# A hybrid decoder step on eight cores: the order of the first loads and of VectorE's and GpSimd's first work, later outer products, paired output stores

## The chip, the cores and the metric

The kernel runs on all 8 NeuronCores of one Trainium2 chip. The metric is the device time in microseconds of one execution, of the slowest core. The cores run the same program on different data and do not talk to each other.

## The reference, cut to what matters

One layer of a decoder: a mixer (a short gated convolution beside a chunked linear recurrence, "mLSTM", with a running-maximum stabiliser), cross attention to a memory, a SwiGLU block and a last RMS norm. SEQ is 2048, D_MODEL 1024, 4 heads of 128, D_FF 2816. All data is float32.

```python
proj = rmsnorm(x, g_mix) @ w_in + b_in          # gb, gc, hc, q, k, v, o, gates
...
C_new = decay * C + einsum('bhs,bhsv,bhsd->bhvd', s, v, k)     # state carried along SEQ
...
hp = hp + mixer(rmsnorm(hp))
hp = hp + cross_attn(rmsnorm(hp, g_cross), pk, pv, w_xq, w_xo)
hp = hp + swiglu(rmsnorm(hp, g_ffn), w_gu, w_down)
y_prompt = rmsnorm(hp, g_final)
```

## The kernel before, in words

**Work and cores.** Each core owns 256 of the 2048 tokens (`OWN`), two tokens of halo and one decode token, so 258 columns (`W`). To get the mLSTM state ahead of its own tokens, each core first runs over 7 blocks of 256 tokens that precede it (`NPRE`; blocks that do not exist are masked), and computes only k, v and the gates there. Then it does its own block through all stages, with 129 weight pieces of 512 KB streamed in by `piece` (L368). Every product is made of three float32r matmuls from a split of each operand into a high and a low part: high x high, high x low, low x high.

**Who does what in the first stage.** SyncE's queue (SP) issues the loads. ScalarE makes the high parts: `x_high` (L1017, a 128x256 tile of x times the norm's gain) and `kv_high` (L980 to L987, a 128x1024 row block of the k and v weights). VectorE makes the low parts: `x_low` (L1318) and `kv_low` (L1312). GpSimd makes the sums of squares for the norm: `half_squares` (L455 to L462). x comes in halves of a block, 4 tiles or 512 KB each, in three buffers (`XH`); half j holds tiles of block j//2. A half is loaded into a buffer once VectorE (`xp_lo_done`) and GpSimd (`xp_sq`) have done with the half three before (L372 to L375). After half 3, GpSimd adds the squares of the core's own tokens (L471 to L476, 8 tiles, needs `x_own`), then goes on with halves 4, 5 and so on.

**The order of SP.** Tile 0 of x, two parts of weight block 0, the gate weights, weight block 1, tiles 1 to 3 of x in one transfer (L383, 384 KB), weight blocks 2 and 3, half 1, weight blocks 4 to 7 (each waits until VectorE has released a buffer), halves 2 and 3, the k/v bias, `x_own` (L394, 1040 KB), the selector, 4 weight pieces, halves 4 to 8.

**Block 0 on TensorE.** It goes weight block by weight block (k = 0 to 7) over six accumulators. For k below 3 (L634) it waits for each high and low part apart; from k = 3 on, `kv_tile` (L562 to L564) runs 18 matmuls for one k, after `xp_lo_done` and `w_lo_done`.

**Blocks 1 to 6 on TensorE.** Six groups i = 0 to 5 for each block c, 24 matmuls each. Before a group it waits until VectorE has emptied the bank (`kv_evac`). In between stand small steps of the recurrence, by a table of places: (c, 2i+1) is the middle of group i of block c, (c, 2i+2) its end. For block b these are `chain_sums`, `chain_turn` (L593), `chain_spread` (L597) and `outer` (L605, 8 matmuls, adds to the state). `block_squares(c)` (L581) stands at the end of group 0; it waits for GpSimd's count of halves (`xp_sq` at least 2c+2) and gives the norm's factor, without which `kv_out` (L1333 to L1336), VectorE's emptying of a bank, cannot start.

**VectorE in this stage.** After weight block 7 it makes the 8 low parts of block 1, then the 6 `kv_out` of block 0. In block c from 2 on: low parts of the next block, `exponents`, `kv_out(c,0)`, `weighted(c-1)` (L1387, L1388: the input of `outer`), `kv_out(c,1)`, `new_states(c-1)` (L1394, waits for `outer`), and then the forget gate's log and the other `kv_out`.

**The end.** The last residual (L1642), its square (L1286), a matmul that sums the squares (L966), the factor (L1043, L1050), then the eight output tiles `x = gained * r_row`: tiles 3 to 7 on VectorE (L1782), tiles 0 to 2 on GpSimd (L544). Five stores go out as tiles come ready: three on SP (L435), two on ScalarE's queue (L1291, L1293). The tiles lie in `x` with a pitch of 260 columns of which 258 are stored; `y` has 258 columns for a tile.

Of the kernel before, what the change touches and what calls it, by code (L numbers as in the profile page):

```python
# [15 lines left out]
ALU = mybir.AluOpType  # L16
# [4 lines left out]
P = 128  # L21
D = 1024
KT = D // P
# [4 lines left out]
HEADS = 4  # L28
# [28 lines left out]
POOL_Y = 3  # L57
# [83 lines left out]
def trunk(nc, x_pre, x_own, mem_x, w_kv, w_st, wg_d, cst_d, mats_d, sel_d, kvb_d, st_conv, st_c, st_n, st_m, kc_d, vc_d,  # L141
          y, o_fin, o_mk, o_mv):
    with ExitStack() as ctx:
# [3 lines left out]
        def sems(names):  # L147
            return [ctx.enter_context(nc.semaphore(n)) for n in names.split()]
# [101 lines left out]
        def cut(n):  # L250
# [34 lines left out]
        first_x, first_w, first_hi = sems("first_x first_w first_hi")  # L285
# [24 lines left out]
        gained_done, last_sq, y_pool, sel_ready, mrows_hi_done, mrows_lo_done = sems(  # L310
            "gained_done last_sq y_pool sel_ready mrows_hi_done mrows_lo_done")
# [5 lines left out]
        def after(eng, s, n):  # L317
            if n > 0:
                eng.wait_ge(s, n)

# [39 lines left out]
        def _(sp):  # L360
# [17 lines left out]
            sp.dma_start(x_raw[:, 0, 0], x_pre[0, :, 0:OWN]).then_inc(first_x, 16)  # L378
# [3 lines left out]
            kv_weights(1)  # L382
            sp.dma_start(x_raw[:, 0, 1:4].rearrange("p k c -> p (k c)"), x_pre[0, :, OWN:4 * OWN]).then_inc(xraw_loaded[0], 16)  # L383
            kv_weights(2)
            kv_weights(3)
# [7 lines left out]
            sp.dma_start(kv_bias[:], kvb_d.to_broadcast([P, D])).then_inc(kvb_loaded, 16)  # L393
            sp.dma_start(x[:], x_own).then_inc(own_loaded, 16)  # L394

            sp.dma_start(xt[0:HEADS].rearrange("p i c -> p (i c)")[:, 0:HEADS * P], sel_d).then_inc(sel_loaded, 16)
            for r in range(NR):
                piece(r)
            for j in range(4, 9):
                half(j)  # L400
# [32 lines left out]
            for m0, m1 in ((POOL_Y, POOL_Y + 1), (POOL_Y + 1, KT - 2), (KT - 2, KT)):  # L433
                sp.wait_ge(y_ready, m1 - POOL_Y)
                sp.dma_start(y[:, m0:m1], x[:, m0:m1, 2:WH]).then_inc(stored, 16)  # L435
            sp.wait_ge(stored, 16 * (3 + 3 + 2))

        @block.gpsimd
        def _(pool):
# [3 lines left out]
            def half_squares(j):  # L443

                b, second = j // 2, j % 2
                dst = acc[:, b % 2, 0:OWN]
                if j == 0:
                    pool.wait_ge(first_x, 16)
                pool.wait_ge(xraw_loaded[j % XH], 16 * (j // XH) + 16)
                src = x_raw[:, j % XH].rearrange("p k c -> p (k c)")  # L450
                after(pool, ss_done, b - 1)
                for i in range(2):
                    after(pool, xp_sq, j if i == 0 else 0)
                    st.settle()
                    st(pool.tensor_tensor(sq[:], src[:, i * 512:(i + 1) * 512], src[:, i * 512:(i + 1) * 512], ALU.mult))  # L455
                    st.settle()
                    if not second and i == 0:
                        st(pool.tensor_tensor(dst, sq[:, 0:OWN], sq[:, OWN:512], ALU.add))
                        continue
                    st(pool.tensor_tensor(sq[:, 0:OWN], sq[:, 0:OWN], sq[:, OWN:512], ALU.add))  # L460
                    st.settle()
                    ins = pool.tensor_tensor(dst, dst, sq[:, 0:OWN], ALU.add)  # L462
                    if i == 1:
                        ins.then_inc(xp_sq, 1)
                    else:
                        st(ins)
# [74 lines left out]
            pool.wait_ge(row_r, 5)  # L541
            pool.wait_ge(gained_done, POOL_Y)
            for m in range(POOL_Y):
                pool.tensor_tensor(x_own_cols[:, m, :], gained[:, m, :], r_row[:, 0:W], ALU.mult).then_inc(y_pool, 1)  # L544

        @block.tensor
        def _(pe):
# [97 lines left out]
            for b in range(NPRE):  # L645
                places = [(1, 2), (1, 5), (1, 7), (1, 9)] if b == 0 else [(1, 10), (1, 12), (2, 2), (2, 5)] if b == 1 else \
                         [(b, 7), (b, 9), (b, 11), (b + 1, 4)]
                for place, step in zip(places, (chain_sums, chain_turn, chain_spread, outer)):
                    steps.setdefault(place, []).append((step, b))
            for c in range(1, NPRE):  # L650
                for i in range(NG):
# [9 lines left out]
                    if i == 0:  # L661
                        block_squares(c)
# [306 lines left out]
        def _(act):  # L969
# [32 lines left out]
            def x_high(c, k):  # L1002
                i = KT * c + k
                j = i // 4
                if i == 0:
                    act.wait_ge(first_x, 16)
                else:
                    act.wait_ge(xraw_loaded[j % XH], 16 * (j // XH) + 16)
# [281 lines left out]
            act.wait_ge(y_pool, 1)  # L1290
            act.dma_start(y[:, 0:1], x[:, 0:1, 2:WH]).then_inc(stored, 16)  # L1291
            act.wait_ge(y_pool, POOL_Y)
            act.dma_start(y[:, 1:POOL_Y], x[:, 1:POOL_Y, 2:WH]).then_inc(stored, 16)  # L1293

        @block.vector
        def _(v):
# [134 lines left out]
            for c in range(1, NPRE):  # L1431
# [7 lines left out]

                for k in range(4):  # L1440
                    x_low(c + 1, k)
                if c == 1:
                    weights_log(0)
# [12 lines left out]
                else:  # L1456
# [4 lines left out]
                    new_states(c - 1)  # L1461
                    extra(0)
                    log_forget(c)
                    extra(1)
# [316 lines left out]
            for m in range(POOL_Y, KT):  # L1781
                v.tensor_tensor(x_own_cols[:, m, :], gained[:, m, :], r_row[:, 0:W], ALU.mult).then_inc(y_ready, 1)  # L1782
# [134 lines left out]
```

## Time and profile before

| | us |
|---|---|
| median of 3 runs | 649.56 (648.98 to 710.66) |
| the profiled execution, its own time | 649.68 |
| its longest span, core 1 | 647.4 |
| spans of the other cores | 644.6 to 647.1 |

The span is the time from a core's first instruction to its last. In the rows below, PE is TensorE's matmuls, PEld its weight loads, DVE is VectorE, ACT ScalarE, POOL GpSimd and SP SyncE; a name with q behind it is an engine's queue of DMA issues. A row of a timeline gives the start in us from the span's start, the duration in us, engine, line of the kernel, operation, output and inputs, shape, the count of instructions merged in the row, and in brackets the idle time before it and who ended it. A merged row's duration is that of the whole stretch.

### The profile page before, as it was taken

What the parts mean: (1) busy time and instruction counts of PE and PEld (TensorE: products, weight loads), DVE (VectorE), ACT (ScalarE), POOL (GpSimd) and SP (SyncE); (2) the same over time, 40 slices, a digit from 0 to 9 for tenths busy, and PEclk for the clock granted to TensorE, in tenths of its full rate; (3) what the DMA queues carried; (4) which work ended last, traced back from release to release, by engine and by line L of the source; (5) the groups of instructions that cost most, each with busy time, mean ns of one, the idle gap of its engine ahead of it and who ended that gap; (6) DMA issues with size and microseconds to landing.
All of it is one profiled execution on the core that took longest, in us unless ns stands there. A gap on an engine that the chain in (4) does not pass through costs nothing.

```text
span 646.8 us, 11449 instructions; the slowest of 8 cores (644.6 to 647.4 us)
## 1 busy us (share of the span) xinstructions
PE 621.6 (96%) x4611; PEld 604.9 (94%) x4611; DVE 405.0 (63%) x704; ACT 263.9 (41%) x460; POOL 232.0 (36%) x226
## 2 busy tenths in 40 slices
PE   7979999999999999999999999999999999999992
PEld 6869999999999999999999997899999999999991
DVE  4985675657644507988878776577555555565532
ACT  5520430212303414545546454445545454453341
POOL 3998705544100000000028920064543444433331
PEclk9979999999999999999999999999999999999997
DMA  7960134202000402544569564276765565566614
GB/s 248 262 229 33 34 98 131 66 1 65 2 1 2 131 1 67 160 148 134 165 197 293 188 203 151 77 198 184 208 192 178 181 193 170 190 193 201 198 63 65
DMA packets 25747, 88.96 MB, mean 138 GB/s; under 512 B 3676, under 2 KB 4956, under 8 KB 25056
## 3 DMA queue, kind: packets, MB, share of 16 engines
q1 hardware_dynamic: 25136, 87.79, 44.8%
q10 hardware_dynamic: 560, 0.46, 0.6%
q8 instruction: 36, 0.59, 0.4%
q14 instruction: 15, 0.12, 0.1%
HBM read 84.54 MB, written 3.69 MB: 136 GB/s over the span
## 4 chain that ended last, share of the span: by engine, by line
PE 92%; DVE 4%; DMA 1%; issue 1%; ACT 1%; SPq 0%; DVEq 0%
PE gb L550 60%; PE gb L562 7%; PE gb L563 7%; PE gb L564 7%; PE side L605 2%; DVE xp_lo L1318 1%; PE side L903 1%; DMA x_raw<-x_pre 1%; DVE sv L1387 1%; PE side L550 1%; DVE wkv_lo L1312 1%; PE side L793 0%; DVE x L1782 0%; PE side L581 0%; PE side L597 0%
## 5 line engine op out<-in xcount | busy, mean ns | idle before, releaser
L1303 DVE TENSOR_TENSOR w_lo<-w_raw,w_hi 128x1024 fp32r<-128x1024 f32 x129 | 167.9, 1308 | 12.7 <-ACT w_hi L994 12.3
L994 ACT ACTIVATE w_hi<-w_raw 128x1024 fp32r<-128x1024 f32 x129 | 136.2, 1058 | 93.2 <-PE gb L550 87.7
L550 PE MATMUL gb<-xn_hi,w_hi 128*128 128x258 f32 (+1 forms) x584 | 166.4, 285 | 0.0
L550 PE MATMUL gb<-xn_hi,w_lo 128*128 128x258 f32 (+1 forms) x584 | 165.9, 284 | 0.0
L550 PE MATMUL gb<-xn_lo,w_hi 128*128 128x258 f32 (+1 forms) x584 | 164.3, 281 | 0.0
L550 PEld LDWEIGHTS gb<-xn_lo,w_hi 128*128 128x128 f32 x584 | 110.1, 189 | 0.1
L550 PEld LDWEIGHTS gb<-xn_hi,w_hi 128*128 128x128 f32 x584 | 109.8, 188 | 0.1
L550 PEld LDWEIGHTS gb<-xn_hi,w_lo 128*128 128x128 f32 x584 | 109.9, 188 | 0.0
L562 PE MATMUL gb<-wkv_hi,xp_hi 128*128 128x352 f32 (+1 forms) x308 | 103.1, 335 | 6.1 <-DVE kvp L1336 4.6
L563 PE MATMUL gb<-wkv_hi,xp_lo 128*128 128x352 f32 (+1 forms) x308 | 99.7, 324 | 0.0
L564 PE MATMUL gb<-wkv_lo,xp_hi 128*128 128x352 f32 (+1 forms) x308 | 98.9, 321 | 0.0
L495 POOL TENSOR_TENSOR act_lo<-mixed,act_hi 128x258 fp32r<-128x258 f32 x8 | 6.8, 849 | 164.6 <-ACT act_hi L1157 164.6
L562 PEld LDWEIGHTS gb<-wkv_hi,xp_hi 128*128 128x128 f32 x308 | 58.9, 191 | 7.3 <-DVE kvp L1336 4.9
L563 PEld LDWEIGHTS gb<-wkv_hi,xp_lo 128*128 128x128 f32 x308 | 59.0, 191 | 0.0
L564 PEld LDWEIGHTS gb<-wkv_lo,xp_hi 128*128 128x128 f32 x308 | 58.9, 191 | 0.0
L536 POOL TENSOR_TENSOR hid<-gate,up 128x258 f32<-128x258 f32 x22 | 35.9, 1632 | 63.8 <-DVE up L1773 55.2
L455 POOL TENSOR_TENSOR sq<-x_raw 128x512 f32<-128x512 f32 x32 | 36.3, 1135 | 61.1 <-DMA x_raw<-x_pre 35.3
L1017 ACT ACTIVATE xp_hi<-x_raw,cst 128x256 fp32r<-128x256 f32 x64 | 29.6, 505 | 62.5 <-PE gb L564 57.0
L550 PE MATMUL gb<-h_hi,w_lo 128*128 128x258 f32 x176 | 49.8, 283 | 0.0
L550 PE MATMUL gb<-h_hi,w_hi 128*128 128x258 f32 x176 | 49.6, 282 | 0.0
L550 PE MATMUL gb<-h_lo,w_hi 128*128 128x258 f32 x176 | 49.5, 281 | 0.0
L1318 DVE SCALAR_TENSOR_TENSOR xp_lo<-x_raw,cst,xp_hi 128x256 fp32r<-128x256 f32 x64 | 38.5, 642 | 4.6 <-ACT xp_hi L1017 4.6
(291 smaller groups left out, 1208.4 us busy)
## 6 DMA issues: line engine op xcount, KB each, us to landing
w_raw<-w_st SPq DMA_DIRECT2D x129, 512.0 KB, 4.2
x_raw<-x_pre SPq DMA_DIRECT2D x13, 512.0 KB, 6.3
w_raw<-w_kv SPq DMA_DIRECT2D x7, 512.0 KB, 6.4
x<-x_own SPq DMA_DIRECT2D x1, 1040.0 KB, 12.9
x_raw<-mem_x SPq DMA_DIRECT2D x2, 512.0 KB, 3.7
k_cache<-kc_d SPq DMA_DIRECT2D x1, 1024.0 KB, 8.0
v_cache<-vc_d SPq DMA_DIRECT2D x1, 1024.0 KB, 10.9
o_mk<-mem_k SPq DMA_DIRECT2D x1, 1024.0 KB, 10.1
```

The source lines that it names most:

```text
L455: st(pool.tensor_tensor(sq[:], src[:, i * 512:(i + 1) * 512], src[:, i * 512:(i + 1) * 512], ALU.mult))
L495: pool.tensor_tensor(act_lo[:, k, :], mixed[:, k, :], act_hi[:, k, :].bitcast(F32), ALU.subtract).then_inc(act_lo_done, 1)
L536: pool.tensor_tensor(hid[:, f % 2, :], gate[:, f % 2, :], up[:, f % 2, :], ALU.mult).then_inc(hid_done, 1)
L550: mm = pe.matmul(out, a, b, start=first and i == 0, stop=last and i == len(pairs) - 1)
L562: pe.matmul(bank[:, 0:c1 - c0], hi, wkv_hi[:, k, c0:c1], start=k == 0, stop=False)
L563: pe.matmul(bank[:, 0:c1 - c0], lo, wkv_hi[:, k, c0:c1], start=False, stop=False)
L564: mm = pe.matmul(bank[:, 0:c2 - c0], hi, wkv_lo[:, k, c0:c2], start=False, stop=k == KT - 1)
L605: mm = pe.matmul(st_banks[h // 2][:, h % 2 * V1:h % 2 * V1 + V1], kvp[:, b % 2, t, h * P:(h + 1) * P], sv[:, t, h, :], start=t == 0, stop= ...
L994: act.activation(w_hi[:, r % NS, :], w_raw[:, i % NR, :], ACT.Copy).then_inc(w_hi_done, 1)
L1017: act.activation(xp_hi[:, slot_x(i), :], x_raw[:, j % XH, k % 4, :], ACT.Copy, scale=col(gain + k)).then_inc(xp_hi_done, 1)
L1303: v.tensor_tensor(w_lo[:, r % NS, :], w_raw[:, i % NR, :], w_hi[:, r % NS, :].bitcast(F32), ALU.subtract).then_inc(w_lo_done, 1)
L1318: v.scalar_tensor_tensor(out=xp_lo[:, slot_x(i), :], in0=x_raw[:, i // 4 % XH, k % 4, :], scalar=col(gain + k), in1=xp_hi[:, slot_x(i), :] ...
```

## The change

- First loads: tile 0 of x as before, then tile 1 ahead of weight block 1, tile 2 ahead of block 2, tile 3 ahead of block 3, each a transfer of 128 KB with a semaphore of its own.
- Halves 4 and 5 are issued ahead of `x_own`; the selector ahead of them.
- GpSimd starts half 2 only after VectorE has made all 8 low parts of block 1 (`xp_lo_done` 16).
- `block_squares(1)` moves from the end of group 0 to the end of group 2 of block 1; those of the other blocks stay.
- `outer(b)` moves one place later: for b = 1 from (2,5) to (2,6), for b from 2 to 5 from (b+1,4) to (b+1,5); that of block 0 stays at (1,9).
- On VectorE `weights_log(0)` goes ahead of the first four low parts of block 2, and `new_states(c-1)` behind the log of the forget gate.
- The output: VectorE alone makes four pairs of tiles, in place in `gained`, whose pitch is 258; four stores of two tiles each, by turns on SP and on ScalarE's queue. GpSimd has no part in it.

```diff
-            sp.dma_start(x_raw[:, 0, 0], x_pre[0, :, 0:OWN]).then_inc(first_x, 16)
+            def first_tile(k):
+                sp.dma_start(x_raw[:, 0, k], x_pre[0, :, k * OWN:(k + 1) * OWN]).then_inc(first_x[k], 16)
+            first_tile(0)
...
-            kv_weights(1)
-            sp.dma_start(x_raw[:, 0, 1:4].rearrange("p k c -> p (k c)"), x_pre[0, :, OWN:4 * OWN]).then_inc(xraw_loaded[0], 16)
-            kv_weights(2)
-            kv_weights(3)
+            for k in range(1, 4):
+                first_tile(k)
+                kv_weights(k)
...
             sp.dma_start(kv_bias[:], kvb_d.to_broadcast([P, D])).then_inc(kvb_loaded, 16)
+            sp.dma_start(xt[0:HEADS].rearrange("p i c -> p (i c)")[:, 0:HEADS * P], sel_d).then_inc(sel_loaded, 16)
+            half(4)
+            half(5)
             sp.dma_start(x[:], x_own).then_inc(own_loaded, 16)
-            sp.dma_start(xt[0:HEADS].rearrange("p i c -> p (i c)")[:, 0:HEADS * P], sel_d).then_inc(sel_loaded, 16)
             for r in range(NR):
                 piece(r)
-            for j in range(4, 9):
+            for j in range(6, 9):
                 half(j)
...
                 if j == 0:
-                    pool.wait_ge(first_x, 16)
-                pool.wait_ge(xraw_loaded[j % XH], 16 * (j // XH) + 16)
+                    for k in range(4):
+                        pool.wait_ge(first_x[k], 16)
+                else:
+                    half_loaded(pool, j)
+                if j == 2:
+                    pool.wait_ge(xp_lo_done, 2 * KT)
...
-                places = [(1, 2), (1, 5), (1, 7), (1, 9)] if b == 0 else [(1, 10), (1, 12), (2, 2), (2, 5)] if b == 1 else \
-                         [(b, 7), (b, 9), (b, 11), (b + 1, 4)]
+                places = [(1, 2), (1, 5), (1, 7), (1, 9)] if b == 0 else [(1, 10), (1, 12), (2, 2), (2, 6)] if b == 1 else \
+                         [(b, 7), (b, 9), (b, 11), (b + 1, 5)]
...
-                    if i == 0:
+                    if i == (2 if c == 1 else 0):
                         block_squares(c)
...
+                if c == 1:
+                    weights_log(0)
                 for k in range(4):
                     x_low(c + 1, k)
                 if c == 1:
-                    weights_log(0)
                     maxima(0)
...
                     kv_out(c, 1)
-                    new_states(c - 1)
                     extra(0)
                     log_forget(c)
+                    new_states(c - 1)
                     extra(1)
...
-            for m in range(POOL_Y, KT):
-                v.tensor_tensor(x_own_cols[:, m, :], gained[:, m, :], r_row[:, 0:W], ALU.mult).then_inc(y_ready, 1)
+            for i in range(PAIRS):
+                two_tiles = gained[:, 2 * i:2 * i + 2, :]
+                v.tensor_tensor(two_tiles, two_tiles, r_row[:, 0:W].rearrange("p (o c) -> p o c", o=1).to_broadcast([P, 2, W]), ALU.mult).then_inc(y_ready, 1)
...
-            for m0, m1 in ((POOL_Y, POOL_Y + 1), (POOL_Y + 1, KT - 2), (KT - 2, KT)):
-                sp.wait_ge(y_ready, m1 - POOL_Y)
-                sp.dma_start(y[:, m0:m1], x[:, m0:m1, 2:WH]).then_inc(stored, 16)
+            for i in range(0, PAIRS, 2):
+                sp.wait_ge(y_ready, i + 1)
+                sp.dma_start(y[:, 2 * i:2 * i + 2], gained[:, 2 * i:2 * i + 2, :]).then_inc(stored, 16)
...
-            act.wait_ge(y_pool, 1)
-            act.dma_start(y[:, 0:1], x[:, 0:1, 2:WH]).then_inc(stored, 16)
-            act.wait_ge(y_pool, POOL_Y)
-            act.dma_start(y[:, 1:POOL_Y], x[:, 1:POOL_Y, 2:WH]).then_inc(stored, 16)
+            for i in range(1, PAIRS, 2):
+                act.wait_ge(y_ready, i + 1)
+                act.dma_start(y[:, 2 * i:2 * i + 2], gained[:, 2 * i:2 * i + 2, :]).then_inc(stored, 16)
...
-            pool.wait_ge(row_r, 5)
-            pool.wait_ge(gained_done, POOL_Y)
-            for m in range(POOL_Y):
-                pool.tensor_tensor(x_own_cols[:, m, :], gained[:, m, :], r_row[:, 0:W], ALU.mult).then_inc(y_pool, 1)
```

`half_loaded(eng, j)`, new, waits for half j as before; half 0 has its four own semaphores. GpSimd's and SP's program order is otherwise as before.

## Rows read from the trace of the kernel before

**Rows 1.** The page: busy times of the engines, and the DMA packets by size.

```profile
PE 621.6 (96%) x4611; PEld 604.9 (94%) x4611; DVE 405.0 (63%) x704; ACT 263.9 (41%) x460; POOL 232.0 (36%) x226
...
DMA packets 25747, 88.96 MB, mean 138 GB/s; under 512 B 3676, under 2 KB 4956, under 8 KB 25056
```

**Rows 2.** Span and mean granted clock of core 7, from the view of all cores.

```profile
core 7: 645.7 us, clock 0.991
```

**Rows 3.** Waits of TensorE, core 1: us in total, times, longest.

```profile
PE side L605 <- DVE sv L1388: 2.1, 3, 0.9
```

**Rows 4.** Waits of TensorE, core 7.

```profile
PE side L605 <- DVE sv L1388: 4.0, 5, 1.0
```

**Rows 5.** Timeline of TensorE, core 1: start of k = 3, start of block 1, squares of block 2.

```profile
19.52 0.39 PE L562 MATMUL gb<-wkv_hi,xp_hi 128*128 128x336 f32 x1 [1.46 <-DVE wkv_lo L1312]
...
39.02 0.65 PE L562 MATMUL gb<-wkv_hi,xp_hi 128*128 128x336 f32 x1 [4.64 <-DVE kvp L1336]
...
72.59 0.50 PE L581 MATMUL side<-mats,acc 128*128 128x1 f32 x4
```

**Rows 6.** The same of core 7.

```profile
19.98 0.39 PE L562 MATMUL gb<-wkv_hi,xp_hi 128*128 128x336 f32 x1 [1.45 <-DVE wkv_lo L1312]
...
37.64 0.42 PE L562 MATMUL gb<-wkv_hi,xp_hi 128*128 128x336 f32 x1 [2.79 <-DVE kvp L1336]
...
69.15 0.50 PE L581 MATMUL side<-mats,acc 128*128 128x1 f32 x4
```

**Rows 7.** Windows, cores 1 and 7: busy by engine, granted clock, DMA share, GB/s.

```profile
39.10:43.00 3.90, 3.90 (x14) 3.90 (x15) 3.83 (x11) 2.59 (x8) 3.51 (x6) 0.50 0.90 320
...
39.10:43.00 3.90, 3.90 (x30) 3.90 (x29) 2.80 (x6) 1.22 (x4) 3.51 (x7) 1.00 0.91 326
```

**Rows 8.** Timeline of VectorE, core 1.

```profile
6.97 1.22 DVE L1312 TENSOR_TENSOR wkv_lo<-w_raw,wkv_hi 128x1024 fp32r<-128x1024 f32 x1
...
17.32 2.06 DVE L1312 TENSOR_TENSOR wkv_lo<-w_raw,wkv_hi 128x1024 fp32r<-128x1024 f32 x1
...
30.45 7.66 DVE L1318 SCALAR_TENSOR_TENSOR xp_lo<-x_raw,cst,xp_hi 128x256 fp32r<-128x256 f32 x8
...
96.26 1.66 DVE L1318 SCALAR_TENSOR_TENSOR xp_lo<-x_raw,cst,xp_hi 128x256 fp32r<-128x256 f32 x4
```

**Rows 9.** Timeline of GpSimd, core 1.

```profile
10.64 1.04 POOL L455 TENSOR_TENSOR sq<-x_raw 128x512 f32<-128x512 f32 x1 [9.80 <-DMA x_raw<-x_pre]
...
23.80 1.61 POOL L462 TENSOR_TENSOR acc<-acc,sq 128x256 f32<-128x256 f32 x1
...
37.79 0.80 POOL L471 TENSOR_TENSOR r_tmp<-x 128x260 f32<-128x260 f32 x1
...
49.69 1.04 POOL L455 TENSOR_TENSOR sq<-x_raw 128x512 f32<-128x512 f32 x1
...
59.55 1.07 POOL L462 TENSOR_TENSOR acc<-acc,sq 128x256 f32<-128x256 f32 x1
...
69.52 2.33 POOL L460 TENSOR_TENSOR sq<-sq 128x256 f32<-128x256 f32 x1
```

**Rows 10.** Timeline of ScalarE, core 1: waits for tile 1 of x and for weight block 5.

```profile
10.53 0.51 ACT L1017 ACTIVATE xp_hi<-x_raw,cst 128x256 fp32r<-128x256 f32 x1 [3.74 <-DMA x_raw<-x_pre]
...
19.20 1.06 ACT L987 ACTIVATE wkv_hi<-w_raw 128x1024 fp32r<-128x1024 f32 x1 [1.00 <-DMA w_raw<-w_kv]
```

**Rows 11.** Timeline of core 1: a VectorE product with a broadcast operand, and the end.

```profile
101.38 1.28 DVE L1387 TENSOR_TENSOR sv<-kvp,small 128x512 f32<-128x512 f32 x2
...
636.45 3.29 DVE L1782 TENSOR_TENSOR x<-gained,r_row 128x258 f32<-128x258 f32 x5 [2.21 <-ACT r_row L1050]
...
636.90 3.24 SPq L435 DMA_DIRECT2D y<-x  x3
```

**Rows 12.** A window near the end of core 1 (columns as in rows 7).

```profile
637.50:646.50 9.00, 0.00 (x0) 0.00 (x0) 2.24 (x4) 0.00 (x0) 1.62 (x2) 0.59 0.77 117
```

**Rows 13.** Issues of DMAs, core 1: KB each, us from issue to landing.

```profile
o_mv<-mem_v SPq DMA_DIRECT2D x1, 1024.0 KB, 8.9
```

More of the change, by code:

```diff
@@ L56 @@
 XH = 3
-POOL_Y = 3
+PAIRS = KT // 2
 WARM = 9
@@ L284, in trunk @@
             "cst_loaded mats_loaded sel_loaded wg_loaded kvb_loaded own_loaded dec_loaded cache_loaded")
-        first_x, first_w, first_hi = sems("first_x first_w first_hi")
+        first_w, first_hi = sems("first_w first_hi")
+        first_x = ring("first_x", 4)
         raw_loaded = ring("raw_loaded", NR)
@@ L309, in trunk @@
         fin_ready, = sems("fin_ready")
-        gained_done, last_sq, y_pool, sel_ready, mrows_hi_done, mrows_lo_done = sems(
-            "gained_done last_sq y_pool sel_ready mrows_hi_done mrows_lo_done")
+        gained_done, last_sq, sel_ready, mrows_hi_done, mrows_lo_done = sems(
+            "gained_done last_sq sel_ready mrows_hi_done mrows_lo_done")
         zeros_ready, mk_hi_done, mk_lo_done, xq_hi_done, xq_lo_done, kq_done, pv_dec_done, sd_done, dmax_done, dexp_done, dp_done, dpt_done, dpt_copied = sems("zeros_ready mk_hi_done mk_lo_done xq_hi_done xq_lo_done kq_done pv_dec_done sd_done dmax_done dexp_done dp_done dpt_done dpt_copied")
@@ L319, in after, with half_loaded @@
                 eng.wait_ge(s, n)
+        def half_loaded(eng, j):
+            eng.wait_ge(xraw_loaded[j % XH], 16 * (j // XH) + (16 if j % XH else 0))
         def unit_done(eng, u):
@@ L432, in _ @@
                     sp.dma_start(o_mv, mem_v[:]).then_inc(stored, 16)
-            for m0, m1 in ((POOL_Y, POOL_Y + 1), (POOL_Y + 1, KT - 2), (KT - 2, KT)):
-                sp.wait_ge(y_ready, m1 - POOL_Y)
-                sp.dma_start(y[:, m0:m1], x[:, m0:m1, 2:WH]).then_inc(stored, 16)
-            sp.wait_ge(stored, 16 * (3 + 3 + 2))
+            for i in range(0, PAIRS, 2):
+                sp.wait_ge(y_ready, i + 1)
+                sp.dma_start(y[:, 2 * i:2 * i + 2], gained[:, 2 * i:2 * i + 2, :]).then_inc(stored, 16)
+            sp.wait_ge(stored, 16 * (3 + PAIRS))
         @block.gpsimd
@@ L1004, in x_high @@
                 j = i // 4
-                if i == 0:
-                    act.wait_ge(first_x, 16)
+                if i < 4:
+                    act.wait_ge(first_x[i], 16)
                 else:
-                    act.wait_ge(xraw_loaded[j % XH], 16 * (j // XH) + 16)
+                    half_loaded(act, j)
                 if i >= XS:
```

## The prediction

> **What bounds the kernel now.** I read the page first: TensorE is busy 96% of the span [rows 1], so only its idle stretches and its slow stretches can be won, and whatever comes behind its last matmul. The spans of the cores come next. They lie within 2.8 us of each other, and since the slowest counts I follow two kinds: core 1 (the slowest) and core 7 [rows 2]. The waits of TensorE then say where it stands still. For `weighted`, ahead of `outer`, it waits 2.1 us in three on core 1 [rows 3] and 4.0 us in five on core 7 [rows 4]. The largest single wait stands before block 1, for the first `kv_out` of block 0: 4.6 us on core 1 [rows 5], 2.8 on core 7, which also waits 1.5 us ahead of k = 3 for the low part of a weight block, as core 1 does [rows 5, 6]. The windows show a second price of that wait: after 4.6 us of idleness core 1's granted clock is 0.50 (1.2 of 2.4 GHz), and 14 matmuls ran in a stretch where core 7, after 2.8 us, kept 1.00 and ran 30 [rows 7]. From the start of block 1 to the squares of block 2 core 1 needs 33.6 us, core 7 31.5 [rows 5, 6].
>
> The wait before block 1 has its cause on VectorE. It makes eight low parts in 7.66 us, where four take 1.66 us without GpSimd beside them, and a `kv_low` in 2.06 us against 1.22 [rows 8]. GpSimd works on squares the whole time from 10.64 us [rows 9]. So VectorE is nearly twice as slow beside GpSimd's two-input operations, and TensorE waits for it.
>
> **Part 1, the first loads.** Now tile 1 comes with tiles 2 and 3, at 10.53 us [rows 10], behind 1568 KB of the queue (128 + 352 + 160 + 32 + 512 + 384). In the new order weight block 1 is complete after 1312 KB. The queue moves about 320 GB/s when full [rows 7], so block 1 is there 256 KB or 0.8 us earlier, and tile 1 earlier still. ScalarE's high part no longer waits for the tile, so VectorE does the pair of k = 1 some 1.4 us earlier, and without GpSimd beside it, as tile 3 now lands at 2080 KB, 512 KB or 1.6 us later: GpSimd starts at about 12.2 us instead of 10.64. The pairs of k = 1 to 3 together I count 1.1 us shorter for the late start of GpSimd. The low part of weight block 3, which ends at 19.4 us now [rows 8], then ends at 19.4 - 1.4 - 1.1 = 16.9 on core 1. Weight block 5 waits on its DMA [rows 10] and its place in the queue is the same, so of the loads behind it little is won. On TensorE k = 3 then starts at about 16.9 us on core 1, and on core 7 at 18.5, where its earlier matmuls end (19.98 less the wait of 1.45 [rows 6]). From k = 3 to the end of block 0 core 7 needs 14.9 us (19.98 to 37.64 less 2.79 [rows 6]): block 0 ends at 31.8 on core 1 and 33.4 on core 7.
>
> **Part 2, GpSimd held back.** GpSimd's halves 0 and 1 take 14.8 us (10.64 to 25.41 [rows 9]) and now run to about 27. Then it waits until VectorE has made the eighth low part of block 1. Between the low part of weight block 3 and the first low part of block 1 lie 11.1 us now (19.38 to 30.45 [rows 8]); less 0.8 us for the last `kv_low`, that puts the eight at 16.9 + 10.3 = 27.2. At 0.415 us each (1.66 / 4) they end at 30.5; I take 31.0. The first `kv_out` ends 0.9 us later at 31.9, so block 1 starts on core 1 at 32.0 instead of 39.02, and on core 7 at 33.4 instead of 37.64. The wait of 4.6 or 2.8 us goes, and the slow clock after it. At the clock of core 7, 31.5 us later, TensorE would stand at the squares of block 2: at 63.5 us on core 1 and 64.9 on core 7.
>
> **What is late next.** The squares of block 2 need GpSimd's half 5. Now there is room: half 5 ends at 60.62 and TensorE comes at 72.59 [rows 5, 9]. After the change GpSimd starts half 2 at 31.1. Two halves take 10.9 us (49.69 to 60.62 [rows 9]), so halves 2 and 3 end at 42.0, well ahead of the squares of block 1, which two places later are due at 32.0 + 12 = 44. `x_own` is now queued behind half 5, and half 5's issue waits for half 2 of the same buffer (about 35.7). From there 512 + 1040 KB at 320 GB/s take 4.9 us, and some 2 us of issue and landing: about 43. The core's own squares take 11.9 us (37.79 to 49.69 [rows 9]) and end at 54.9; halves 4 and 5 take 10.9 more. The second group of low parts of block 2 falls in half 5, and one such collision costs GpSimd 1.5 us (2.33 against 0.80 for an operation of that size [rows 9]). Half 5 ends at 67.3, the squares of block 2 run at 67.4. TensorE thus waits 3.9 us there on core 1 and 2.5 on core 7, and a part of what part 2 won is given back. Behind SP's wait for half 2 stand `x_own`, four weight pieces (needed in block 2) and halves 6 to 8 (block 3 on): they have tens of microseconds. Moved squares of block 1 delay its first `kv_out` by two groups, and that bank is needed only two groups after; I count it at nothing, bounds 0 to +0.5.
>
> **Part 3, `outer` later.** A group takes about 4 us and the waits ahead of `outer` are at most 1.0 us [rows 3, 4], so one place (half a group) hides them. The one of block 0 keeps its place. Won: 1.8 us on core 1 (2.1 less 0.3 in block 1), 3.1 on core 7 (4.0 less 0.9). `new_states` waits later, with the log of the forget gate now ahead of it and nothing urgent behind; bounds 0 and the whole 2.1 or 4.0.
>
> **Part 4, the end.** VectorE's five tiles run 3.29 us beside GpSimd's three. Alone, a 128x512 product with a broadcast operand takes 0.64 us (1.28 for two), so four pairs take 2.6 us [rows 11]: the last is ready 0.7 us earlier, the first 0.3 later. The stores drain for some 9 us at 117 GB/s [rows 12], and the span ends at 647.4 when the last has landed. The packets grow from 1032 to 2064 bytes (the 1280 between 512 B and 2 KB [rows 1] are the 1024 of `y`, 128 of the first tile and 128 of a part of weight block 0). The nearest row is the store of `mem_v`, 1024 KB in 8 KB rows, landed in 8.9 us beside loads [rows 13], where the five of `y` take 10.5 us from the first issue at 636.90 [rows 11] to the end: 1.6 us less. I take -1.5, the nearest row. Bounds: +0.3 (the same drain, begun 0.3 later) and -3.7 (the drain keeps up, and the last pair, issued at 639.1, lands 4.6 us later, about half of what the 1024 KB need).
>
> The Trainium skill weighs in here (DMA: Bandwidth & Descriptors, Specifications): transfers of 512 B or more reach line rate. By that rule 1032 B rows are long enough already and the drain would not shorten; the sum would end at 643.2 instead of 641.7. The drain at 117 GB/s, far below the 320 of the loads, neither proves nor excludes it.
>
> **The sum.** Core 1: 67.4 + (647.4 - 72.59) - 1.8 - 1.5 = 638.9. Core 7: 67.4 + (645.7 - 69.15) - 3.1 - 1.5 = 639.4. The profiled execution took 649.68, 2.3 us more than its span, and stands 0.1 above the median of 649.56. So 639.4 + 2.3 = **641.7 us**, 7.9 us or 1.2% below the median.
>
> **Rivals.**
> - *GpSimd is in time* (0.25). If halves 2 to 5 meet VectorE less or `x_own` lands before half 3 ends, TensorE passes block 2's squares without a wait. Then core 7 decides: 64.9 instead of 67.4, so 639.2 us. For it: from half 2 to half 5 GpSimd's chain is 37 operations long, and less than 0.1 us on each is all it takes. Against: `x_own` cannot be issued before half 2 is done.
> - *The drain stays* (0.08). HBM writes, not the count of packets, set it: the last term is 0.0, and the time 643.2.
> - *The clock falls again* (0.09). TensorE's new wait of 2.5 to 3.9 us lies between one that left the clock alone (2.8, core 7) and one that halved it (4.6, core 1) [rows 7]. 33.6 - 31.5 = 2.1 us more: 643.8.
> - *Slower than before* (0.03). The same chain of GpSimd's at its contended price. A sum of squares beside VectorE's low parts costs up to 1.5 us more, as in [rows 9]; if 6 of the operations between half 2 and half 5 pay it beyond the one counted, 9 us, the gain of 7.9 is gone (650.7), and with 14 it is 662.7. VectorE's work there is mostly `kv_out` out of the accumulators, beside which GpSimd kept its pace, so this needs the low parts of blocks 2 and 3 to fall almost wholly into it.
> - *All goes well* (0.13): GpSimd in time, a drain that keeps up and the loads 1 us better than counted: 639.2 - 2.2 - 1.0 = 636.0.
>
> The forecast itself has 0.42, with a range of its own of 640 to 643.5.
>
> **Chances and range.** A measurement of this kernel tells about 2% from no change, 13 us. Faster by more (below 636.6) needs the last rival: 0.13. Slower by more (above 662.6) is half of the fourth, rounded up: 0.02. The rest, 0.85, lies within 2%. The range from 636.4 to 645.5 takes in the bounds of the end and of the clock, and leaves out the slower rival and the best of the last one.
>
> **What would show it.** Right: no wait of TensorE for `kvp` before block 1, which starts at 32 to 34 us at full clock; eight low parts of block 1 in under 4 us; GpSimd idle from about 27 to 31; TensorE waiting 2 to 4 us at L581 in block 2 for GpSimd; no waits at L605 from block 2 on; 640 packets between 512 B and 2 KB; the last store landing 9.5 us after the factor, not 11. Wrong: low parts that still take 0.9 us with GpSimd silent, a wait for the squares of block 1, or block 1 starting above 36 us.

## The result, and the profile after

The changed kernel takes 643.45 us (median of 4 runs) where the kernel before took 650.09 beside it; the ratio is 0.9898, with a 95% interval from 0.9884 to 0.9912. That is 1.0% faster, inside the 2% that a measurement of this kernel tells from no change. The forecast was 641.7 us, in a range of 636.4 to 645.5. The total came out near it, but several steps behind it were off, and that they nearly cancel is luck. One of the four times of the changed kernel and one each of e3, e7 and e9 fell in a slower state that any kernel here shows at times; the medians count them, the ratios leave them out.

The profiled execution took 643.11 us. Its spans, from the view of all cores (core 2 is the slowest, core 4 the fastest):

```profile
core 2: 640.0 us, clock 0.991
...
core 4: 635.1 us, clock 0.994
...
core 7: 639.7 us, clock 0.990
```

The page answers to [rows 1]. TensorE's share is 97% now, and of the packets between 512 B and 2 KB, 640 are left (4332 less 3692), as forecast:

```profile
PE 621.3 (97%) x4611; PEld 604.7 (94%) x4611; DVE 404.6 (63%) x703; ACT 263.7 (41%) x460; POOL 230.5 (36%) x223
...
DMA packets 25508, 88.98 MB, mean 139 GB/s; under 512 B 3692, under 2 KB 4332, under 8 KB 24816
```

TensorE's timeline on core 7 is the counterpart of [rows 6]. The first three rows are k = 3, the start of block 1 and the squares of block 2; the last two show matmuls behind those squares and a little later:

```profile
18.18 0.39 PE L570 MATMUL gb<-wkv_hi,xp_hi 128*128 128x336 f32 x1 [1.37 <-DVE wkv_lo L1319]
...
32.97 0.42 PE L570 MATMUL gb<-wkv_hi,xp_hi 128*128 128x336 f32 x1
...
69.98 1.01 PE L589 MATMUL side<-mats,acc 128*128 128x1 f32 x4 [5.85 <-POOL acc L474]
...
72.43 0.48 PE L570 MATMUL gb<-wkv_hi,xp_hi 128*128 128x336 f32 x1
...
75.19 0.31 PE L570 MATMUL gb<-wkv_hi,xp_hi 128*128 128x336 f32 x1
```

Block 1 starts at 32.97 us with no wait, where it started at 37.64 after 2.79 us of idleness. But 31 us later TensorE stands 5.85 us for GpSimd, and the squares of block 2 run at 69.98, later than the 69.15 of before: the whole early gain is given back there. The wait also costs clock, as the windows of core 2 show (columns as in [rows 7]; its squares ran at 70.10). Block 1 ran at a granted clock of 1.00. Behind the wait 14 matmuls ran in 3.8 us at a granted clock of 0.50, then 27 at 1.00:

```profile
35.00:55.00 20.00, 19.97 (x132) 19.09 (x131) 14.09 (x34) 2.63 (x10) 15.16 (x20) 1.00 0.73 212
71.20:75.00 3.80, 3.80 (x14) 3.78 (x15) 3.20 (x10) 1.58 (x4) 3.49 (x5) 0.50 0.41 134
75.20:79.00 3.80, 3.80 (x27) 3.80 (x26) 3.52 (x6) 1.31 (x4) 3.33 (x5) 1.00 0.00 0
```

Why GpSimd is late stands in three timelines of core 2. VectorE first (to compare with [rows 8]):

```profile
16.26 2.06 DVE L1319 TENSOR_TENSOR wkv_lo<-w_raw,wkv_hi 128x1024 fp32r<-128x1024 f32 x1
...
29.09 3.25 DVE L1325 SCALAR_TENSOR_TENSOR xp_lo<-x_raw,cst,xp_hi 128x256 fp32r<-128x256 f32 x8
```

The eight low parts take 3.25 us beside an idle GpSimd, instead of 7.66. GpSimd's timeline (to compare with [rows 9]):

```profile
13.27 1.09 POOL L467 TENSOR_TENSOR sq<-x_raw 128x512 f32<-128x512 f32 x1 [12.43 <-DMA x_raw<-x_pre]
...
32.47 1.04 POOL L467 TENSOR_TENSOR sq<-x_raw 128x512 f32<-128x512 f32 x1 [4.38 <-DVE xp_lo L1325]
...
46.26 0.62 POOL L483 TENSOR_TENSOR r_tmp<-x 128x260 f32<-128x260 f32 x1 [3.37 <-DMA x<-x_own]
...
61.33 2.12 POOL L472 TENSOR_TENSOR sq<-sq 128x256 f32<-128x256 f32 x1
...
69.32 0.72 POOL L474 TENSOR_TENSOR acc<-acc,sq 128x256 f32<-128x256 f32 x1
```

It stands twice: 4.38 us in the new hold, and 3.37 us for `x_own`. SP's queue says why the second one:

```profile
28.16 9.32 SPq L380 DMA_DIRECT2D x_raw<-x_pre  x2
37.53 0.43 SPq L404 DMA_DIRECT2D x<-x_own  x1
38.02 3.04 SPq L373 DMA_DIRECT2D w_raw<-w_st  x4
```

SP stands 9 us ahead of the issue of half 5 until half 2 is squared. `x_own` needs no buffer of the halves; it is issued at 37.53 only because it is queued behind, and from there it needs 8.7 us beside half 5 and four weight pieces, as the list of issues says (KB, us from issue to landing):

```profile
x<-x_own SPq DMA_DIRECT2D x1, 1040.0 KB, 8.7
```

The end of core 2, as in [rows 11]: four pairs in 2.51 us, four stores from two queues.

```profile
633.23 2.51 DVE L1791 TENSOR_TENSOR gained<-gained,r_row 128x516 f32<-128x516 f32 x4 [2.20 <-ACT r_row L1058]
...
633.95 1.55 SPq L443 DMA_DIRECT2D y<-gained  x2
...
634.56 1.55 ACTq L1300 DMA_DIRECT2D y<-gained  x2
```

```profile
635.00:636.00 1.00, 0.00 (x0) 0.00 (x0) 0.74 (x2) 0.00 (x0) 0.00 (x0) 0.50 1.01 376
636.00:637.00 1.00, 0.00 (x0) 0.00 (x0) 0.00 (x0) 0.00 (x0) 0.00 (x0) 0.50 1.06 297
637.00:638.00 1.00, 0.00 (x0) 0.00 (x0) 0.00 (x0) 0.00 (x0) 0.00 (x0) 0.50 0.99 254
```

These three windows of core 2, of 1 us each from the middle of the drain, show 254 to 376 GB/s. The 117 of [rows 12] are no counterpart, as they are a mean over 9 us with the drain's thin ends; a like mean stands below, with e6. From the start of the last products (the factor is ready then) to the span's end core 2 needs 640.0 - 633.23 = 6.8 us, where core 1 of the kernel before needed 647.4 - 636.45 = 10.95.

### The profile page after: what moved, and what is told of

It reads as the page before. It is cut to its first block, busy times and chain, and to the rows that moved or that the text cites. A ratio compares the mean times of both kernels' runs of the same rounds, so it can differ in the third digit from the quotient of the medians.

```text
span 639.8 us, 11447 instructions; the slowest of 8 cores (635.1 to 640.0 us)
## 1 busy us (share of the span) xinstructions
PE 620.4 (97%) x4611; PEld 603.9 (94%) x4611; DVE 404.9 (63%) x703; ACT 263.0 (41%) x460; POOL 231.2 (36%) x223
## 2 busy tenths in 40 slices
DMA packets 25507, 88.96 MB, mean 139 GB/s; under 512 B 3692, under 2 KB 4332, under 8 KB 24816
## 3 DMA queue, kind: packets, MB, share of 16 engines
q1 hardware_dynamic: 25024, 87.66, 46.2%
## 4 chain that ended last, share of the span: by engine, by line
PE 88%; POOL 3%; DMA 1%; DVE 0%; issue 0%; ACT 0%; DVEq 0%; SPq 0%; POOLq 0%
PE gb L558 61%; PE gb L570 6%; PE gb L571 6%; PE gb L572 6%; PE side L613 2%; DMA x<-x_own 1%; PE side L911 1%; PE side L558 1%; POOL r_tmp L488 1%; POOL sq L486 1%; POOL sq L467 1%; POOL sq L472 1%; PE side L589 0%; PE side L801 0%; POOL acc L474 0%
## 5 line engine op out<-in xcount | busy, mean ns | idle before, releaser
L486 POOL TENSOR_TENSOR sq<-x 128x258 f32<-128x258 f32 (+1 forms) x27 | 23.9, 886 | 37.8 <-DVE x L1650 36.4
```

The lines of the kernel that those rows point to most:

```text
L486: st(pool.tensor_tensor(sq[:, 0:n], a, a, ALU.mult))
```

## The experiments

Times are medians; the ratio is to the kernel before on the same chip, with its 95% interval. The changed kernel stands at 0.9898.

| run | what differs | us | ratio |
|---|---|---|---|
| e1 | `x_own` issued early | 638.77 | 0.9831 [0.9814, 0.9848] |
| e2 | squares of block 2 later | 638.24 | 0.9828 [0.9800, 0.9857] |
| e3 | both | 637.03 | 0.9800 [0.9778, 0.9822] |
| e4 | no hold of GpSimd | 641.44 | 0.9875 [0.9856, 0.9895] |
| e5 | the old end | 647.35 | 0.9959 [0.9943, 0.9976] |
| e6 | stores of 1032-byte pieces | 647.67 | 0.9959 [0.9943, 0.9974] |
| e7 | e3, `outer` early | 642.68 | 0.9878 [0.9856, 0.9899] |
| e8 | e3, old order of the first loads | 635.73 | 0.9780 [0.9762, 0.9797] |
| e9 | `outer` early | 647.24 | 0.9965 [0.9953, 0.9978] |
| e10 | old order of the first loads | 642.22 | 0.9888 [0.9875, 0.9902] |
| e11 | e3, no hold of GpSimd | 642.75 | 0.9898 [0.9885, 0.9912] |

**The wait at the squares of block 2 (e1 to e3).** The first run moves one line:

```diff
             sp.dma_start(kv_bias[:], kvb_d.to_broadcast([P, D])).then_inc(kvb_loaded, 16)
+            sp.dma_start(x[:], x_own).then_inc(own_loaded, 16)
             sp.dma_start(xt[0:HEADS]...
             half(4)
             half(5)
-            sp.dma_start(x[:], x_own).then_inc(own_loaded, 16)
```

> The changed kernel with one line moved: the load of x_own is issued ahead of halves 4 and 5 again, as in the kernel before. Theory (the load's place in the queue starts GpSimd late): in the changed kernel GpSimd stands 3.4 us for x_own before its own squares on core 2 (to 46.26 us). Loaded early, x_own is there when half 3 ends (42.9), the own squares start 3.4 us earlier, half 5 ends near 66.7 instead of 70.04 and TensorE waits about 2.5 us instead of 5.9 for the squares of block 2; a wait this short left the clock at 1.00 on core 7 of the kernel before, so the 1.6 us of slow clock go too: 643.1 - 3.4 - 1.6 = 638.1 us, ratio to the kernel before about 0.982. Rival (GpSimd's operations, run beside VectorE, set the end of half 5 and absorb an earlier start): the wait stays above 5 us and the time within 1 us of 643.1. Second rival: halves 4 and 5, now loaded behind x_own, arrive late and the idle time of GpSimd moves there.

SP issues it at 19.91 us on core 2, GpSimd has no wait for it any more, and the own squares start at 42.11. TensorE's wait is 2.17 us:

```profile
65.97 0.61 PE L589 MATMUL side<-mats,acc 128*128 128x1 f32 x4 [2.17 <-POOL acc L474]
...
68.22 0.48 PE L570 MATMUL gb<-wkv_hi,xp_hi 128*128 128x336 f32 x1
```

638.77 us against the 638.1 expected: the theory holds, and its rivals (a chain that absorbs the earlier start, a wait moved to halves 4 and 5) don't. One part of the expectation is wrong: the clock did fall after 2.17 us of waiting (matmuls of 0.48 us on core 2). It fell on seven cores; core 6 kept 1.00 after a wait of the same length.

The second run leaves GpSimd alone and asks later for its result:

```diff
-                    if i == (2 if c == 1 else 0):
+                    if i == (2 if c == 1 else 1 if c == 2 else 0):
                         block_squares(c)
```

> The changed kernel with the squares of block 2 one group later on TensorE (behind group 1 of the block instead of group 0; block 1 has them behind group 2 already). Nothing on GpSimd changes. Theory (nothing else needs those squares so early; TensorE merely stands in order): a group takes about 4.1 us, so the wait of 5.9 us falls to about 1.8, and with it the slow clock behind it (1.6 us): 643.1 - 4.1 - 1.6 = 637.4 us, ratio to the kernel before about 0.981. Rival (the chain behind the squares is the true end: ScalarE's scale, the first kv_out of block 2, weighted, outer two groups on): the wait comes back at outer of block 1 or at the bank of group 4 in place of the one removed, and the time stays within 1 us of 643.1.

The waits at the squares are 0.2 to 2.7 us by core (the view of waits, core 0, and core 1 below it):

```profile
PE side L589 <- POOL acc L474: 2.7, 1, 2.7
```

```profile
PE side L613 <- DVE sv L1395: 0.3, 1, 0.3
PE side L589 <- POOL acc L474: 0.2, 1, 0.2
```

638.24 us where 637.4 was expected. What came back is 0.3 us at `outer` and 0.7 in `chain_turn` (L601), on some of the cores. So little behind the squares was urgent: one group more of room was to be had for almost nothing.

> Both edits at once: x_own ahead of halves 4 and 5, and the squares of block 2 one group later. If each edit is worth what the theory says (3.4 us of GpSimd's start, 4.1 us of TensorE's order), together 7.5 us they cover the wait of 5.9 us with 1.6 us to spare: no wait of TensorE for GpSimd in block 2, no slow clock behind it, 643.1 - 5.9 - 1.6 = 635.6 us, ratio to the kernel before 0.978. If the wait only moves to outer of block 1 or to the accumulator banks, 638 or more.

With both edits no core waits for GpSimd in block 2, and the windows show full clock. This is the stretch from 60 to 86 us on core 2, with the two edits and, below, in the changed kernel:

```profile
60.00:86.00 26.00, 24.88 (x164) 24.00 (x163) 21.13 (x42) 6.27 (x15) 23.53 (x23) 1.00 0.33 100
```

```profile
60.00:86.00 26.00, 20.12 (x121) 19.75 (x121) 18.52 (x35) 5.24 (x12) 23.59 (x24) 0.87 0.19 61
```

The gain is less than expected, 637.03 where 635.6 stood: small waits of 0.7 and 0.8 us (for VectorE, in `chain_turn` and at `outer`) take a part of it.

**The hold of GpSimd (e4, e11).** The same two lines go from the changed kernel (e4) and from the version with both edits (e11):

```diff
-                if j == 2:
-                    pool.wait_ge(xp_lo_done, 2 * KT)
```

> The changed kernel without GpSimd's wait for the sixteenth low part ahead of half 2, so that halves 2 and 3 run beside VectorE's eight low parts of block 1, as in the kernel before; all other edits stay. Theory (VectorE is nearly twice as slow beside GpSimd, and the hold only moves the loss): the eight low parts take about 7.5 us again instead of 3.25, block 1 starts 3 to 4 us later after a wait of TensorE for the first kv_out (2.8 to 4 us), and in exchange GpSimd is about 4 us earlier, so that TensorE's wait at the squares of block 2 falls from 5.9 to about 0 to 1 us. 643.1 + 4 - 5.5 - 1.6 (slow clock) = 640 us, up to 642 where the clock falls before block 1 instead: no slower than with the hold, ratio 0.985 to 0.988. Rival (the hold earns its 4 us and the later wait has other causes, x_own and the chain of GpSimd): 647 us, ratio 0.995.

VectorE's eight low parts take 7.97 us again on core 2, and TensorE waits 4.65 us ahead of block 1, with the clock down behind it; in block 2 it doesn't wait for GpSimd. The two timelines:

```profile
28.79 7.97 DVE L1323 SCALAR_TENSOR_TENSOR xp_lo<-x_raw,cst,xp_hi 128x256 fp32r<-128x256 f32 x8
```

```profile
37.66 0.65 PE L568 MATMUL gb<-wkv_hi,xp_hi 128*128 128x336 f32 x1 [4.65 <-DVE kvp L1341]
38.11 0.48 PE L569 MATMUL gb<-wkv_hi,xp_lo 128*128 128x336 f32 x1
```

641.44 us, as the theory had it (640 to 642): in the changed kernel the hold is worth nothing; its removal rather saves some 2 us, though the intervals of the two ratios still touch.

> The version with both edits (x_own ahead of halves 4 and 5, squares of block 2 one group later) without GpSimd's wait ahead of half 2. With the two edits TensorE has no wait at the squares of block 2 that could give the hold's gain back. Theory (the hold is worth the wait before block 1 wherever nothing behind it absorbs the gain): a wait of 4.6 us for the first kv_out of block 0 returns, with 1 to 2 us of slow clock behind it on most cores: 637.0 + 4.6 + 1.0 = 642.6 us, ratio to the kernel before 0.988 to 0.990. Rival (the hold is worth nothing by itself, as its removal from the changed kernel suggests): within 1.5 us of 637.0.

642.75 us against 637.03 with the hold: here it is worth 5.7 us. The same edit wins some 6 us or nothing at all, by whether what it puts off is asked for at once behind it.

**The end (e5, e6).** In e5 the old end is put back whole (three tiles by GpSimd, five by VectorE, five stores out of `x`). In e6 only the place of the products changes, and with it the size of a piece in SBUF:

```diff
-                sp.dma_start(y[:, 2 * i:2 * i + 2], gained[:, 2 * i:2 * i + 2, :]).then_inc(stored, 16)
+                sp.dma_start(y[:, 2 * i:2 * i + 2], x[:, 2 * i:2 * i + 2, 2:WH]).then_inc(stored, 16)
...
-                v.tensor_tensor(two_tiles, two_tiles, ...
+                v.tensor_tensor(x_own_cols[:, 2 * i:2 * i + 2, :], two_tiles, ...
```

> The changed kernel with the output's end of the kernel before: five tiles multiplied by VectorE and three by GpSimd into x (pitch 260), stored by five DMAs. All earlier edits stay. From the two traces the new end is about 4.3 us shorter (6.8 us from the factor to the last landing against 11.0 to 11.3): 643.1 + 4.3 = 647.4 us, ratio to the kernel before about 0.996. Rival, the size in the prediction: 1.5 us, so 644.6 us, ratio 0.992, and the rest of the difference between the traces belongs to something else.

> The changed kernel with the same four pairs on VectorE and the same four stores on the same two queues, but the product goes to x, whose tiles lie 260 floats apart, and the stores read it there: a store of two tiles then has two pieces of 1032 bytes for each partition instead of one of 2064. Theory (the size of the packets sets the drain: 1024 packets of 1032 bytes took 6.5 to 8.5 us before, 512 of 2064 take 2.9 to 3.8 now): 3 to 5 us longer, 646 to 648 us, the drain again near 117 GB/s. Rival (GpSimd's part, the split on two queues and the earlier issues made the end shorter, not the packets): within 1 us of 643.1. A strided write on VectorE may cost up to 0.3 us under both.

Both end at a ratio of 0.9959, some 4 us above the changed kernel. VectorE's four pairs still take 2.51 us in e6, the queues and the issues are the same, and yet the drain of core 7 runs at 121 GB/s, against 176 on core 2 of the changed kernel over a like stretch from the first issue to the end:

```profile
635.50:644.20 8.70, 0.00 (x0) 0.00 (x0) 2.00 (x4) 0.00 (x0) 0.00 (x0) 0.64 0.66 121
```

```profile
634.00:640.00 6.00, 0.00 (x0) 0.00 (x0) 1.74 (x3) 0.00 (x0) 0.00 (x0) 0.58 0.57 176
```

From the factor to the end the mean over the eight cores is 11.1 us in the kernel before, 10.1 in e5, 9.3 in e6 and 6.5 in the changed kernel. The profiles thus put 2.8 us on the size of the packets and 0.8 on the rest; the times alone don't part e5 from e6. That e6 nevertheless takes some 4 us more has a reason in the cores that count: the slowest of e6, core 4, needs 10.7 us for its end, the slowest of the changed kernel, core 2, needs 6.8. Core by core the median store on SP lands 3.6 to 6.5 us after its issue in e6 and 2.3 to 3.4 in the changed kernel; core 7 of e6, and core 2 of the changed kernel below it:

```profile
y<-x SPq DMA_DIRECT2D x2, 258.0 KB, 5.5
```

```profile
y<-gained SPq DMA_DIRECT2D x2, 258.0 KB, 3.4
```

With the size of a piece e6 also changes where the stores read: `x`, whose tiles begin two columns into their rows, for `gained`. No run parts the two.

By the rule weighed ahead of the result (the Trainium skill, DMA: Bandwidth & Descriptors, Specifications) stores of 512 B or more reach line rate. It doesn't hold for these stores: 1032 and 2064 bytes are both above it, and the ends differ by 2.8 us on 1032 KB.

**`outer` one place later (e7, e9).** The old place, and `new_states` back ahead of the forget gate's log:

```diff
-                places = ... (2, 2), (2, 6)] if b == 1 else [(b, 7), (b, 9), (b, 11), (b + 1, 5)]
+                places = ... (2, 2), (2, 5)] if b == 1 else [(b, 7), (b, 9), (b, 11), (b + 1, 4)]
```

> The version with both edits (x_own ahead of halves 4 and 5, squares of block 2 one group later), and outer one place earlier again, as in the kernel before, with new_states ahead of the forget gate's log. Theory: the waits ahead of outer from block 2 on come back at the size they had, 0.7 to 1.0 us in each block, 1.8 to 3.1 us in all: 637.0 + 2.5 = 639.5 us, ratio to the kernel before 0.983 to 0.985. Rival (those waits were a copy of other delays that are gone, or the bank waits take their place): within 1 us of 637.0.

It costs 5.7 us (5.1 by the ratios), more than expected, but this run doesn't answer the question cleanly: the largest of its waits, 2.34 us in block 2, comes from the squares that e3 had moved there (`weighted` of block 1 stands behind the first `kv_out` of block 2). Core 2:

```profile
73.17 3.55 PE L613 MATMUL side<-sv,kvp 128*128 128x129 f32 x16 [2.34 <-DVE sv L1395]
```

> The changed kernel with outer one place earlier again and new_states ahead of the forget gate's log, nothing else undone; the clean form of the run e7_outer_early, in which a part of the waits (2.3 us of 4.5, in block 2) came from the squares that were moved there. Theory: about three waits of 0.7 to 1.0 us come back in blocks 3 to 5 and, in block 2, one set by the wait for the squares: 643.1 + 2.5 = 645.6 us (644.9 to 646.2), ratio to the kernel before about 0.9935. Rival (in the changed kernel they are covered by TensorE's wait for the squares): they lie behind that wait, so it cannot cover them; if the time stays within 0.7 us of 643.1 the waits before were not on the path.

Undone in the changed kernel alone, the waits at `outer` are 1.8 to 3.0 us by core, the size they were expected to have (core 2):

```profile
PE side L613 <- DVE sv L1395: 3.0, 4, 0.9
PE gb L570 <- DVE wkv_lo L1319: 1.1, 1, 1.1
PE side L974 <- ACT xt L1294: 0.5, 1, 0.5
PE side L596 <- DVE small L1353: 0.3, 1, 0.3
```

The time is 647.24 us, 3.8 more than the changed kernel where 2.5 was expected. Most of the difference is that a wait costs more than the idle time in its row. The squares of blocks 4 and 5 on core 7 show it, in the kernel before and, below, in the changed kernel:

```profile
123.71 0.50 PE L581 MATMUL side<-mats,acc 128*128 128x1 f32 x4
...
150.87 0.50 PE L581 MATMUL side<-mats,acc 128*128 128x1 f32 x4
```

```profile
124.83 0.50 PE L589 MATMUL side<-mats,acc 128*128 128x1 f32 x4
...
150.80 0.50 PE L589 MATMUL side<-mats,acc 128*128 128x1 f32 x4
```

A block with one wait of 0.92 us ahead of `outer` takes 27.16 us, a block without one 25.97: 1.19 us less. In e9 such blocks take 27.15 to 27.17 again, and the one block there that has `outer` early but no wait (block 3 on core 5) takes 25.96, so the price hangs on the wait. The stretch from the squares of block 3 to those of block 6 is 2.4 to 3.5 us longer by core than in the changed kernel, where the idle time adds up to 1.8 to 2.7. The wait at L596, in `chain_sums`, adds 0.2 to 0.7 us. In the profiled execution cores 0 and 3 also waited 7.4 us at the squares of block 2 instead of 5.9; that lies ahead of the edit's waits, so it need not belong to the edit, and I leave that part open.

**The first loads (e8, e10).** Weight block 1 ahead of tiles 1 to 3 again, in the version with both edits (e8) and in the changed kernel alone (e10):

```diff
+            kv_weights(1)
             for k in range(1, 4):
                 first_tile(k)
-                kv_weights(k)
+            kv_weights(2)
+            kv_weights(3)
```

> The version with both edits, and the first loads in the old order: weight block 1, then tiles 1 to 3 (three loads, each with its semaphore), then weight blocks 2 and 3. Theory of the prediction (tile 1 late behind weight block 1, and GpSimd 1.6 us earlier beside VectorE): the low part of weight block 3 ends 1.5 to 2.5 us later, k = 3 starts at 19.5 to 20.4 us instead of 18.3, and block 1 as much later: 637.0 + 1.6 = 638.6 us, ratio 0.982. Rival (VectorE's work up to the eight low parts sets the start of block 1, and GpSimd ends its two halves earlier in exchange): k = 3 later, but the eight low parts begin within 0.5 us of 29 us as in both kernels, and the time within 0.7 us of 637.0.

> The changed kernel with the first loads in the old order (weight block 1, tiles 1 to 3 one by one, weight blocks 2 and 3), nothing else undone. Theory from the run e8_loads_old (the order buys k = 3 on TensorE, but the eight low parts of block 1 begin no earlier, as GpSimd's first two halves then run longer beside VectorE): no loss, 642 to 643.5 us, ratio 0.988 to 0.990. Rival, the prediction's part 1 (VectorE 1.4 us earlier and 1.1 us less beside GpSimd): 1.0 to 2.5 us slower, 644.1 to 645.6.

Neither loses anything: 635.73 us in e8 (637.03 without) and 642.22 in e10 (643.45 without), each within or at the edge of the other's interval. On core 0 of e10, k = 3 starts at 19.72 us (18.47 in the changed kernel), but the eight low parts begin at 29.32 (29.09):

```profile
29.32 3.25 DVE L1327 SCALAR_TENSOR_TENSOR xp_lo<-x_raw,cst,xp_hi 128x256 fp32r<-128x256 f32 x8
```

GpSimd starts at 12.01 us there instead of 13.33, ends its first two halves earlier in exchange, and stands 5.92 us in the hold instead of 4.38. VectorE then makes its last pair of block 0 without GpSimd beside it. The order buys speed at k = 1 to 3 and pays for it at k = 7. Version e8 is the fastest of all, 2.2% below the kernel before and ahead of the changed kernel (the intervals of the ratios, 0.9762 to 0.9797 and 0.9884 to 0.9912, don't meet).

Two parts of the change have no run of their own: `block_squares(1)` two groups later, and `weights_log(0)` ahead of the first low parts of block 2.

## Why the prediction was right, and where it was wrong

On core 7 the predicted span was 639.4 us and the measured one 639.7. By terms: the squares of block 2 ran at 69.98 instead of 67.4 (+2.6); from there to the factor the kernel won 2.1 us (633.97 - 69.15 = 564.8 before, 632.70 - 69.98 = 562.7 after) where the waits at `outer` alone were counted with 3.1 (+1.0); the end won 11.7 - 7.0 = 4.7 instead of 1.5 (-3.2). Together +0.4. The +1.0 is itself made of two: behind the squares of block 2 the slow clock, counted with nothing, costs 2.1 us (the 15th matmul starts 5.06 us after them instead of 2.96), and `outer` won some 4.2 us instead of 3.1. The slowest core's span was 640.0, and 3.1 us lay outside it instead of 2.3.

- **Block 1 at 32 to 34 us, full clock, no wait for `kvp`, low parts under 4 us: right.** 32.97 on core 7, 33.25 on core 2, and 3.25 us. The reason was right as well: with the hold taken out the low parts took 7.97 us and the wait was back (e4). The rule in the Trainium skill (SBUF — State Buffer, SBUF: two separate sides) is that a VectorE operation with two inputs in SBUF and a GpSimd operation reading there hold shared ports in turn, each for a whole instruction. The trace agrees: 1.00 us for a low part beside GpSimd and 0.41 without.
- **Part 1, the first loads: wrong in what it is worth.** The low part of weight block 3 was put at 16.9 us on core 1; it ended there at 18.1, and at 18.3 on core 2 (16.26 + 2.06). The pair of k = 1 did come earlier, but the 1.1 us counted for the late start of GpSimd were lost again: VectorE, now faster, stood 1.13 and 1.34 us on core 1 for ScalarE's high parts of weight blocks 1 and 2, and ScalarE stood for those blocks' loads. The second of the two waits:

```profile
13.47 1.75 DVE L1319 TENSOR_TENSOR wkv_lo<-w_raw,wkv_hi 128x1024 fp32r<-128x1024 f32 x1 [1.34 <-ACT wkv_hi L995]
```

And the step "that puts the eight at 27.2" carried the lead on to the eight low parts, while halves 0 and 1, begun later, ran beside VectorE until 28.1 on core 2: they began at 29.09 there, and at 28.86 on core 1. The old order gives the same time (e8, e10).
- **The squares of block 2 become the bound, for GpSimd's half 5: right in place and cause, wrong in size.** 5.85 us on core 7 where 2.5 was written. The term that failed is "about 43" for `x_own`: it landed at 46.2. GpSimd started half 2 at 32.5 instead of 31.1, so SP got to `x_own` later; and from the end of half 2 (37.1) to the landing, half 5 and `x_own` took 9.1 us instead of the 7 that were counted, with four weight pieces queued right behind them. From there the chain was as counted (46.26 to 70.04, 23.8 us; predicted 43 to 67.3, 24.3). With `x_own` issued early the wait is 2.2 us (e1). That the wait sets the time is shown by e1 to e3, which take away 4.7, 5.2 and 6.4 us.
- **The clock: the rival (0.09) came true.** The forecast took a wait of 2.5 to 3.9 us to leave the clock alone, between rows with 2.8 and 4.6. The wait was longer, and 14 matmuls ran at 0.50. But the length of the wait was a poor guide: in e1 the clock also fell after 2.17 us, on seven cores of eight. And the row with 2.8 was read from core 7 alone. In the same execution of the kernel before core 0 waited as long, 2.78 us, and its clock fell (core 2 likewise; core 4 kept it):

```profile
37.84 0.42 PE L562 MATMUL gb<-wkv_hi,xp_hi 128*128 128x336 f32 x1 [2.78 <-DVE kvp L1336]
```

```profile
38.50:41.50 3.00, 3.00 (x13) 3.00 (x12) 2.96 (x7) 0.90 (x3) 2.77 (x5) 0.50 1.04 295
```

- **`outer` later: right in cause, too small.** The waits from block 2 on are gone on every core, and 1.8 to 2.7 us of them come back when it is undone (e9), against the 1.8 and 3.1 counted. But the sum took the idle time for the whole price: four blocks with a wait each won 4.2 us on core 7.
- **The end: right in sign and cause, too small.** -1.5 was taken from a store of 8 KB rows that ran beside loads; -4 is what e5 and e6 measure, outside the bound of -3.7. The row that was nearest in bytes shared the queue with other traffic, which may be why it was slow; no run shows it.

## What to carry to other kernels

When a stall is removed by holding an engine back, follow that engine to the next place where its result is asked for, and move that place or its inputs too: here the hold alone won nothing, and with one load issued earlier and one step asked for a group later it won nearly 6 us. A load that waits for no buffer must not be queued behind one that does. And a final store whose drain ends the kernel is worth laying out so that the two tiles of a pair lie side by side.

## What the hardware showed that I had not expected

- With the size of a piece went the pace of the last stores: 1032 KB left at 121 GB/s, averaged from the first issue to the end, in pieces of 1032 bytes (core 7 of e6) and at 176 in pieces of 2064 (core 2 of the changed kernel); in windows of 1 us from the middle of the drain the former moved 142 to 216 GB/s and the latter 254 to 376.
- After a wait of 2.17 us TensorE's clock halved on core 2 of e1 and stayed at 1.00 on core 6 (same kernel, same wait). In the kernel before it halved after 2.78 us on cores 0 and 2 and stayed on cores 4 and 7. In e2 it halved on core 3 behind a wait of 1.77 us.
- Taking a wait of 0.92 us out of a block of TensorE's work made the block 1.19 us shorter (27.16 to 25.97 us, core 7).
- The landing of `x_own`, and with it TensorE's wait, varied by core within one execution: issued at 36.82 us on core 4 of the changed kernel it was used at 43.74, with a wait of 4.3 us; on core 2 issued at 37.53 and used at 46.26, with 5.9.
